# A hybrid attention and MLP layer on one core: four up-projection blocks computed in two halves of 256 rows, with two later products placed between the halves

## The chip, the cores and the metric

The kernel runs on one core of a Trainium2 chip. A core has a matrix engine (TensorE, PE in the views), a vector engine (DVE), a scalar engine (ACT), a general engine (GpSimd, POOL) and a queue engine for transfers (SP). TensorE writes its results into eight banks of accumulator memory, and DVE and ACT read them from there. The metric is the device time of one execution in microseconds (us); lower is better.

## The reference

One layer with 512 rows (positions) of width 1024: two attention mixers, an output projection added to the input, then a normalised MLP with squared ReLU. The change lies where the output projection ends and the MLP begins:

```python
mix = jnp.concatenate([rms_norm(o_a, grp_norm_mla[l]), rms_norm(o_b, grp_norm_nsa[l])], axis=-1)
x = x + mix @ w_o[l]
h2 = rms_norm(x, ln2_g[l])
x = x + jnp.square(jax.nn.relu(h2 @ w_up[l])) @ w_down[l]
```

with `D_MODEL = 1024`, `SEQ = 512`, `D_FF = 4096`, everything in float32.

## The kernel before

**Products in three parts.** A float32 product is computed from operands split in a high and a low half (`hi`, `lo`): for each chunk of 128 contraction columns TensorE runs hi times hi, hi times lo and lo times hi. ACT makes the high half with a copy (L965 for weights, L1284 for sums, L978 for turned rows), DVE makes the low half with a subtraction (L1393, L1881, L1407). A product that reads an operand has to wait for its low half.

**Rows and blocks.** The 512 rows are four tiles of 128, handled from tile 3 (last) to tile 0 (first). Tiles 2 and 3 are the late rows, tiles 0 and 1 the early ones. `D_FF` is 32 blocks of 128. The first four blocks (`up(f, ...)`, f from 0 to 3, `STARTED = 4`) are computed directly: 8 chunks of 3 matmuls for any set of rows, into one bank each. The other 28 blocks form 14 pairs (`PAIRS`). A pair is computed with a Strassen-like scheme of seven products of half size: "G3" and "G4" from the pair's own weights P (`own_products`), "B22" and "B11" from A (`sum_products`, which ends with the product "G1" from a difference of weights d), "G6" and "G7" from B (`last_products`). Each is 12 matmuls on 256 columns, so a pair has 84. The factors G are sums of quarters of the normalised rows; part a=1 (rows of tiles 1 and 3) can be formed before part a=0 (tiles 0 and 2). DVE forms them in `factor_sum`, and `factor_low` makes their low half.

**Order.** Each engine has its own queue, written out by hand in program order; semaphores connect them. TensorE ends the output projection with four pieces for tile 0 (`project_out(1, 0, c, j)`), goes on with the direct blocks (L2432 to L2434), in the middle of which it turns the last normalised tile (`turn_ln("ln2", 0)`, L2128), and then starts the pairs (L2502 to L2504). For tile 0 DVE adds the projection to `x` (L1810), ACT squares it (L1221), POOL takes the root (L922) and DVE scales (L1431, `ln_row`).

**Weights.** SP loads 512 KB pieces into three slots `raw` in the order up 0 to 3, P0, A0, P1, B0, A1, P2, B1, A2, P3 and so on (L727). A load waits until the piece three places earlier has been split (for a P piece: until the low half of its difference d, L1895, is made). The split halves live in five slots (`RING`); one is free once the product that reads it is done.

**Inside a pair.** In the loop over pairs ACT first splits P of pair p+2, then squares the diagonal blocks of p-1, then copies the A products (`keep(p)`, L1305). DVE then forms the cross part (`cross_out(p)`, L1904, behind `split_lo` of the same P piece), and `last_products(p)` waits for it, since it adds to the same bank. After that ACT squares the cross part and splits d of p+2, and DVE makes its low half, which frees the slot for P of p+3.

Of the kernel before, what the change touches and what calls it, by code (L numbers as in the profile page):

```python
# [325 lines left out]
def build(nc, a, out, known):  # L326
    with ExitStack() as ctx:
# [158 lines left out]
            return act_hi[:, k:k + 4, cols:cols + 2 * P], act_lo[:, k:k + 4, cols:cols + 2 * P]  # L486

        def g_part(g, a):
            return g_tmp[{"G1": 0, "G4": 1, "G7": 2, "G3": 3, "G6": 5 - a}[g]]

        def kept_rows(t, half):

# [456 lines left out]
        def _(act):  # L949
# [18 lines left out]
            def after(group):  # L968
                for n in SPLIT_AFTER.get(group, ()):
                    split_hi(n)  # L970
# [252 lines left out]
            def ln_his(t, halves=range(2)):  # L1223
                for half in halves:
                    to_hi(("ln2", t, half), act_hi[:, 4 * half:4 * half + 4, t * P:(t + 1) * P], 4, P)
# [89 lines left out]
            ln_his(1, [0])  # L1315
            to_hi(("mix", 1, 0), act_hi[:, 4:8, 0:P], 4, P)
            ln_his(1, [1])
            for g in ("G1", "G4", "G7"):
                factor_hi_of(g, 1)
            after(("wo", 1, 0, 0))  # L1320
            ln_square(0)
            after(("wo", 1, 0, 1))
            diff_hi(0)
            ln_his(0)
            factor_hi_of("G3", 1)
            for g in ("G4", "G1", "G7", "G3"):
                factor_hi_of(g, 0)
            for f in range(STARTED):
                key = ("up", f)
# [52 lines left out]
        def _(dve):  # L1382
# [469 lines left out]
            dve.wait_ge(*turned.at(("mix", 1, 2)))  # L1852
            dve.tensor_scalar(mix_row[:, 1, :], o_nsa[:, 0, :], rs_mix[:, NT:NT + 1], None, ALU.mult).then_inc(*mixed_last.mark())


            def factor_sum(g, a):

                late = lambda half: kept_rows(a + 2, half)
                early = lambda half: TD[bank_of("T", ("ln2", a, half))].rearrange("p (k s) -> p k s", k=4)
                dst = g_part(g, a)  # L1860
                if a == 0 and g != "G6":
                    dve.wait_ge(*g_lo.at((g, 1)))
                if g == "G1":
                    ins = dve.tensor_tensor(dst, early(0), late(1), ALU.add)
                elif g == "G3":
                    ins = dve.tensor_tensor(dst, late(0), late(1), ALU.subtract)
                elif g == "G4":
                    dve.tensor_copy(dst, early(0)).then_inc(*g_kept.mark(a))
                    dve.wait_ge(*g_kept.at(a))
                    ins = dve.tensor_tensor(dst, early(1), dst, ALU.subtract)  # L1870
                elif g == "G6":
                    ins = dve.scalar_tensor_tensor(dst, early(0), -1.0, late(0), ALU.mult, ALU.subtract)
                else:
                    ins = dve.scalar_tensor_tensor(dst, early(1), -1.0, late(1), ALU.mult, ALU.subtract)
                ins.then_inc(*g_sum.mark((g, a)))
# [46 lines left out]
            def row_diffs(i):  # L1922
# [2 lines left out]
                dve.tensor_tensor(quadrant((0, 1), i), quadrant((0, 0), i), quadrant((0, 1), i), ALU.subtract)  # L1925
                dve.tensor_tensor(quadrant((1, 0), i), quadrant((1, 0), i), quadrant((1, 1), i), ALU.subtract).then_inc(*uv_done.mark(i))

            ln_lows(1, "ln2", [0])
            mix_lows(1, 0)
            ln_lows(1, "ln2", [1])  # L1930
            for g in ("G1", "G4", "G7", "G6"):
                factor_sum(g, 1)
            residual(1, 0, 0)
            after(("wo", 1, 0, 0))
            residual(1, 0, 1)
            ln2_rows(0)
            after(("wo", 1, 0, 1))
            diff_of(0)
            for g in ("G4", "G1", "G7"):
                factor_low(g, 1)  # L1940
            diff_lo(0)
            ln_lows(0, "ln2")
            factor_sum("G3", 1)
            for g in ("G4", "G1", "G7"):
                factor_sum(g, 0)
            factor_low("G3", 1)
            factor_low("G4", 0)
            factor_sum("G3", 0)
            factor_low("G1", 0)
            factor_low("G7", 0)  # L1950
            factor_low("G3", 0)
            factor_sum("G6", 0)
            after(("up", 1))
            diff_of(1)
# [135 lines left out]
        def _(pe):  # L2090
# [316 lines left out]
            def project_out(g, t, c, j):  # L2407
# [15 lines left out]
                elif t == WO_LAST[g]:  # L2423
                    used(ins, "wo", i)

            def up(f, cols, ks=range(KD)):

                dst = up_bank(f)[:, cols]
                h, l = piece("up", f)
                for k in ks:  # L2430
                    ws = slice(k * P, (k + 1) * P)
                    pe.matmul(dst, h[:, ws], act_hi[:, k, cols], start=k == 0, stop=False)  # L2432
                    pe.matmul(dst, h[:, ws], act_lo[:, k, cols], start=False, stop=False)  # L2433
                    ins = pe.matmul(dst, l[:, ws], act_hi[:, k, cols], start=False, stop=k == KD - 1)  # L2434
                return ins
# [3 lines left out]
            for n in range(last + 10):  # L2439
                if n == N_MLA:  # L2440
                    pe.wait_ge(*dve_step.at(("turned", NORMS[-1])))
                if n < last:
                    if UNITS[n] == ("cmp", NT - 1, 0):
                        pe.wait_ge(*dve_step.at("k_cmp"))
                    score_unit(n)
                if n < N_MLA:
                    for r, key in enumerate(ROWS):
                        here = [i for i in range(4) if unit_of(r, i) == n]
                        if here:
                            project(*key, here)  # L2450
                if n in TURN_AT:
                    turn_heads(*TURN_AT[n])
                compress(n - N_MLA)
                if n - 4 >= 0 and n - 4 < last:
                    if not paired(out_of(n - 4)):
                        mix_unit(n - 4)
                    elif last_of_four(n - 4):
                        for k in four_of(n - 4):
                            mix_pair(k)
                if n - 2 >= 0 and n - 2 < last:  # L2460
                    turn_unit(n - 2)
                if n - 6 in LAST_PAIRED:
                    turn_out(LAST_PAIRED[n - 6])
                if n - 4 in NORM_AT:
                    turn_nsa(NORM_AT[n - 4])
                if n in MIX_TURN:
                    turn_mix(1, MIX_TURN[n])
                for job in WO_AT.get(n - N_MLA, ()):
                    project_out(*job)
                for t in (3, 2):  # L2470
                    if n - N_MLA == LN2_AT[t][2]:
                        turn_ln("ln2", t, kind="D")
                if n == last + 6:

                    pe.wait_ge(*turn_lo.at(("ln2", 2, 1)))
                    up(0, slice(2 * P, SEQ))
                    up(1, slice(2 * P, SEQ), range(KD // 2))


            turn_ln("ln2", 1)  # L2480
            turn_mix(1, 0)
            up(1, slice(2 * P, SEQ), range(KD // 2, KD))
            for c in range(2):
                for j in range(2):
                    project_out(1, 0, c, j)
            pe.wait_ge(*turn_lo.at(("ln2", 1, 1)))
            up(0, slice(P, 2 * P))
            up(1, slice(P, 2 * P))
            up(2, slice(P, SEQ))
            turn_ln("ln2", 0)  # L2490
            up(3, slice(P, SEQ))
            pe.wait_ge(*turn_lo.at(("ln2", 0, 1)))
            for f in range(STARTED):
                up(f, slice(0, P)).then_inc(*dense_done.mark(("up", f)))


            def pair_product(dst, w, g, start=True, onto=False):

# [8 lines left out]
            def own_products(p):  # L2507

                x_ = pair_banks(p)[0]
                if p == 0:  # L2510
                    for g in ("G3", "G4"):
                        pe.wait_ge(*g_lo.at((g, 0)))
                    pe.wait_ge(*x2_done.at((1, 0, 1)))
                elif p == 1:
                    pe.wait_ge(*relu_done.at(1))
                else:
                    pe.wait_ge(*pair_out.at(("diagonal", p - 2)))
                h, l = piece("P", p)
                pair_product(x_[:, 0:2 * P], (h[:, 512:1024], l[:, 512:1024]), "G4")
                pair_product(x_[:, 2 * P:4 * P], (h[:, 0:512], l[:, 0:512]), "G3", start=False, onto=True).then_inc(*dense_done.mark(("P", p)))  # L2520

            def sum_products(p):

                _, z_, w_ = pair_banks(p)
                if p >= 2:
                    pe.wait_ge(*pair_out.at(("first", p - 2)))
                h, l = piece("A", p)
                pair_product(z_[:, 0:2 * P], (h[:, 0:512], l[:, 0:512]), "B22")
                pair_product(z_[:, 2 * P:4 * P], (h[:, 512:1024], l[:, 512:1024]), "B11").then_inc(*dense_done.mark(("A", p)))
                if p == 0:  # L2530
                    pe.wait_ge(*g_lo.at(("G1", 0)))
                    pe.wait_ge(*g_sum.at(("G6", 0)))
                pe.wait_ge(*lo_done.at(("d", p)))
                pair_product(w_, d_halves[p % 2], "G1").then_inc(*dense_done.mark(("D", p)))
# [53 lines left out]
                    elif t == 1:  # L2588
                        ins.then_inc(*job_used.mark(d))

            own_products(0)
            for p in range(PAIRS):
                sum_products(p)
                if p + 1 < PAIRS:
# [85 lines left out]
```

## Time and profile before

| quantity | value |
|---|---|
| time, median of 3 runs | 645.41 us (645.12 to 646.32) |
| profiled execution: span from the first to the last instruction | 643.3 us |
| median of the runs less that span | 2.1 us |
| TensorE busy | 632.1 us (98%) |
| VectorE busy | 497.3 us (77%) |
| ScalarE busy | 399.1 us (62%) |

The profiled execution is known by its span alone; its device time isn't listed apart. Times in the views count from the first instruction of that execution. The direct blocks behind the output projection take from 321.09 to 346.36 us, the pairs from there to about 487 us, and the down projection follows.

### The profile page before, as it was taken

The numbers are of one execution on the slowest core, as the hardware profiler recorded it, in microseconds if no ns is written. First come the engines' busy times: TensorE is split into PE (matmuls) and PEld (weight loads), VectorE is DVE, ScalarE is ACT, GpSimd is POOL, SyncE is SP. The second block draws the span as 40 slices with busy tenths as digits, with TensorE's granted clock in tenths as the row PEclk, the third lists the DMA queues.
The fourth block names the chain that finished last, engine by engine and source line by source line (L and its number), as shares of the span: only waits on it lengthen the run. The fifth ranks groups of instructions, "written<-read, shape, count | busy, mean of one in ns | idle before, by whom it ended". The sixth has DMA issues, their size and how long they took to land.

```text
span 643.3 us, 11728 instructions
## 1 busy us (share of the span) xinstructions
PE 632.1 (98%) x4153; PEld 560.3 (87%) x4153; DVE 497.3 (77%) x913; ACT 399.1 (62%) x791; POOL 171.9 (27%) x236
## 2 busy tenths in 40 slices
PE   7999999999999999999999999999999999999998
PEld 4999788887789888887999999999998788888886
DVE  6665766589887878897885787777768999897676
ACT  6864675567897647657447666756647555664561
POOL 5656656434412202212110011110111221222200
DMA  9871729998988955995372687788877899999984
GB/s 337 311 268 71 261 72 356 290 292 207 263 255 274 343 178 173 286 288 106 67 198 99 170 230 213 195 230 196 214 179 168 201 245 224 225 239 269 261 258 150
DMA packets 34507, 142.50 MB, mean 222 GB/s; under 512 B 5159, under 2 KB 5543, under 8 KB 33488
## 3 DMA queue, kind: packets, MB, share of 16 engines
q1 hardware_dynamic: 22688, 83.72, 37.4%
q0 software_dynamic: 10208, 34.88, 29.8%
q10 hardware_dynamic: 1552, 23.14, 9.6%
q8 instruction: 34, 0.56, 0.3%
q14 instruction: 25, 0.20, 0.1%
HBM read 139.57 MB, written 65.06 MB: 318 GB/s over the span
## 4 chain that ended last, share of the span: by engine, by line
PE 91%; DVE 4%; ACT 2%; issue 1%; DMA 1%; SPq 0%; ACTq 0%; DVEq 0%
PE bank L2108 15%; PE bank L2109 15%; PE bank L2110 15%; PE bank L2502 7%; PE bank L2504 7%; PE bank L2503 7%; PE bank L2128 7%; PE bank L2337 3%; PE bank L2280 2%; PE bank L2319 2%; PE bank L2434 2%; PE bank L2433 2%; PE bank L2432 2%; PE bank L2291 1%; PE bank L2292 1%
## 5 line engine op out<-in xcount | busy, mean ns | idle before, releaser
L868 POOL DMA_DIRECT2D down_sums<-w_down x64 | 50.0, 781 | 235.0 <-PE bank L2504 143.0
L1393 DVE TENSOR_TENSOR w_lo<-raw,w_hi 128x1024 fp32r<-128x1024 f32 (+3 forms) x70 | 80.9, 1169 | 26.5 <-ACT w_hi L965 26.1
L2108 PE MATMUL bank<-w_hi,act_hi 128*128 128x512 f32 (+3 forms) x224 | 89.2, 398 | 3.2 <-DVE w_lo L1393 3.0
L965 ACT ACTIVATE w_hi<-raw 128x1024 fp32r<-128x1024 f32 (+3 forms) x70 | 68.1, 991 | 34.1 <-DMA raw<-w_pairs 27.3
L2109 PE MATMUL bank<-w_lo,act_hi 128*128 128x512 f32 (+3 forms) x224 | 79.7, 356 | 0.0
L2110 PE MATMUL bank<-w_hi,act_lo 128*128 128x512 f32 (+3 forms) x224 | 79.7, 356 | 0.0
L1119 ACT ACTIVATE p_buf<-s_buf,stats 128x128 f32<-128x128 f32 (+3 forms) x96 | 53.8, 561 | 32.4 <-PE bank L2128 17.3
L1354 ACT ACTIVATE w_hi<-raw 128x1024 fp32r<-128x1024 f32 x31 | 32.8, 1058 | 35.7 <-DMA raw<-down_sums 18.1
L2108 PE MATMUL bank<-w_hi,s_all 128*128 128x512 f32 x140 | 54.6, 390 | 0.0
L2109 PE MATMUL bank<-w_lo,s_all 128*128 128x512 f32 x140 | 54.5, 389 | 0.0
L2110 PE MATMUL bank<-w_hi,s_all 128*128 128x512 f32 x140 | 54.5, 389 | 0.0
L2108 PEld LDWEIGHTS bank<-w_hi,act_hi 128*128 128x128 f32 x224 | 42.1, 188 | 12.7 <-issue 5.3
L2502 PE MATMUL bank<-g_all,w_hi 128*128 128x256 f32 x168 | 47.6, 283 | 0.0
L2504 PE MATMUL bank<-act_hi,w_lo 128*128 128x256 f32 x168 | 47.5, 283 | 0.0
L2503 PE MATMUL bank<-act_lo,w_hi 128*128 128x256 f32 x168 | 47.5, 283 | 0.0
L2504 PE MATMUL bank<-g_all,w_lo 128*128 128x256 f32 x168 | 47.5, 283 | 0.0
L2503 PE MATMUL bank<-g_all,w_hi 128*128 128x256 f32 x168 | 47.5, 283 | 0.0
L2502 PE MATMUL bank<-act_hi,w_hi 128*128 128x256 f32 x168 | 47.5, 283 | 0.0
L2109 PEld LDWEIGHTS bank<-w_lo,act_hi 128*128 128x128 f32 x224 | 42.3, 189 | 5.9 <-issue 1.2
L2110 PEld LDWEIGHTS bank<-w_hi,act_lo 128*128 128x128 f32 x224 | 42.1, 188 | 5.4
L1991 DVE TENSOR_TENSOR w_lo<-raw,w_hi 128x1024 fp32r<-128x1024 f32 x31 | 37.8, 1220 | 10.5 <-ACT w_hi L1354 10.5
L2128 PE MATMUL bank<-consts,p_buf 128*128 128x128 f32 x248 | 45.0, 279 | 1.0 <-ACT m_k L1068 0.3
(317 smaller groups left out, 1833.6 us busy)
## 6 DMA issues: line engine op xcount, KB each, us to landing
down_sums<-w_down ACTq DMA_DIRECT2D x32, 512.0 KB, 6.3
down_sums<-w_down POOLq DMA_DIRECT2D x64, 256.0 KB, 5.9
raw<-down_sums SPq DMA_DIRECT2D x32, 512.0 KB, 5.3
up_sums<-w_pairs POOLq DMA_DIRECT2D x28, 512.0 KB, 9.8
raw<-up_sums SPq DMA_DIRECT2D x28, 512.0 KB, 4.8
raw<-weights SPq DMA_DIRECT2D x26, 512.0 KB, 5.7
up_sums<-w_pairs SPq DMA_DIRECT2D x16, 512.0 KB, 6.6
raw<-w_down SPq DMA_DIRECT2D x16, 512.0 KB, 5.3
```

Of the source, the lines that this page charges most:

```text
L868: pool.dma_start(sums_dram[k, rows_], a["w_down"][SUMS[m][1], step, rows_], accum_op=ALU.add, max_dma_last_dim=4096).then_inc(*sum_added[k ...
L965: ins = act.activation(hi[:, 0:width], raw[:, n % RAW, 0:width], ACT.Copy)
L1119: act.activation(p_buf[:, n % 2, 0:nk], s_buf[:, n % 2, 0:nk], ACT.Exp, scale=-1.0, bias=neg_max[:, m:m + 1], accum_out=den[:, d:d + 1]).t ...
L1393: ins = dve.tensor_tensor(lo[:, 0:width], raw[:, n % RAW, 0:width], hi[:, 0:width].bitcast(F32), ALU.subtract)
L1991: dve.tensor_tensor(lo, src, hi.bitcast(F32), ALU.subtract).then_inc(*lo_done.mark(JOBS[d]))
L2108: pe.matmul(dst, a_h, w_h, start=start, stop=False, skip_group_check=onto)
L2109: pe.matmul(dst, a_h, w_l, start=False, stop=False, skip_group_check=onto)
L2110: return pe.matmul(dst, a_l, w_h, start=False, stop=stop, skip_group_check=onto)
L2128: ins = pe.transpose(bank[0:m, i * step:i * step + k], tile, ident[0:k, 0:k])
L2502: pe.matmul(dst, h[:, k * P:(k + 1) * P], g_h[:, k, :], start=start and k == 0, stop=False, skip_group_check=onto)
L2503: pe.matmul(dst, h[:, k * P:(k + 1) * P], g_l[:, k, :], start=False, stop=False, skip_group_check=onto)
L2504: ins = pe.matmul(dst, l[:, k * P:(k + 1) * P], g_h[:, k, :], start=False, stop=k == KD // 2 - 1, skip_group_check=onto)
```

## The change

The four direct blocks are computed in two halves of 256 rows. Before, blocks 0 and 1 had rows 256 to 511, then 128 to 255, then 0 to 127, and blocks 2 and 3 had rows 128 to 511, then 0 to 127. After, each has rows 256 to 511 and then 0 to 255. Between the halves stand two products of pair 0, "G3" and "B22"; its "G4" and "B11" come behind the second halves. "G3" opens the bank that "G4" then adds to. So that "G3" and "B22" have their operands, the sums for "G3" (both parts) and the splits of up 2, up 3, P0 and A0 move up in the queues of ACT and DVE, part a=0 of "G3" gets a buffer of its own, and the difference of P0 and the other factors move down.

```diff
@@ g_part
-            return g_tmp[{"G1": 0, "G4": 1, "G7": 2, "G3": 3, "G6": 5 - a}[g]]
+            return g_tmp[{"G1": 0, "G4": 1, "G7": 2, "G3": 5 - 2 * a, "G6": 5 - a}[g]]
@@ scalar engine
-            for g in ("G1", "G4", "G7"):
+            for g in ("G3", "G1", "G4"):
                 factor_hi_of(g, 1)
-            after(("wo", 1, 0, 0))
+            split_hi(PIECE_AT["up", 2])
+            factor_hi_of("G7", 1)
+            split_hi(PIECE_AT["up", 3])
             ln_square(0)
-            after(("wo", 1, 0, 1))
+            split_hi(PIECE_AT["P", 0])
+            factor_hi_of("G3", 0)
+            split_hi(PIECE_AT["A", 0])
+            ln_his(0)
             diff_hi(0)
-            ln_his(0)
-            factor_hi_of("G3", 1)
-            for g in ("G4", "G1", "G7", "G3"):
+            for g in ("G4", "G1", "G7"):
                 factor_hi_of(g, 0)
@@ vector engine, factor_sum
-                if a == 0 and g != "G6":
+                if a == 0 and g in ("G1", "G4", "G7"):
                     dve.wait_ge(*g_lo.at((g, 1)))
+                if (g, a) == ("G6", 0):
+                    dve.wait_ge(*g_lo.at(("G3", 0)))
@@ vector engine, the order
+            factor_sum("G3", 1)
             ln_lows(1, "ln2", [0])
             mix_lows(1, 0)
             ln_lows(1, "ln2", [1])
             for g in ("G1", "G4", "G7", "G6"):
                 factor_sum(g, 1)
+            split_lo(PIECE_AT["up", 2])
             residual(1, 0, 0)
-            after(("wo", 1, 0, 0))
             residual(1, 0, 1)
+            split_lo(PIECE_AT["up", 3])
+            factor_low("G3", 1)
+            factor_sum("G3", 0)
             ln2_rows(0)
...
@@ tensor engine
             for c in range(2):
                 for j in range(2):
                     project_out(1, 0, c, j)
-            pe.wait_ge(*turn_lo.at(("ln2", 1, 1)))
-            up(0, slice(P, 2 * P))
-            up(1, slice(P, 2 * P))
-            up(2, slice(P, SEQ))
+            up(2, late_rows)
+            up(3, late_rows, range(KD // 2))
             turn_ln("ln2", 0)
-            up(3, slice(P, SEQ))
-            pe.wait_ge(*turn_lo.at(("ln2", 0, 1)))
-            for f in range(STARTED):
-                up(f, slice(0, P)).then_inc(*dense_done.mark(("up", f)))
+            up(3, late_rows, range(KD // 2, KD))
...
+            def first_own_products(late):
+
+                x_, z_, _ = pair_banks(0)
+                h, l = piece("P", 0)
+                if late:
+                    pe.wait_ge(*x2_done.at((1, 0, 1)))
+                    pe.wait_ge(*g_lo.at(("G3", 0)))
+                    pair_product(x_[:, 2 * P:4 * P], (h[:, 0:512], l[:, 0:512]), "G3")
+                    h, l = piece("A", 0)
+                    pair_product(z_[:, 0:2 * P], (h[:, 0:512], l[:, 0:512]), "B22")
+                else:
+                    pe.wait_ge(*g_lo.at(("G4", 0)))
+                    pair_product(x_[:, 0:2 * P], (h[:, 512:1024], l[:, 512:1024]), "G4", start=False, onto=True).then_inc(*dense_done.mark(("P", 0)))
...
-            own_products(0)
+            first_own_products(True)
+            for t in (1, 0):
+                pe.wait_ge(*turn_lo.at(("ln2", t, 1)))
+            for f in range(STARTED):
+                up(f, early_rows).then_inc(*dense_done.mark(("up", f)))
+            first_own_products(False)
```

On TensorE, behind the output projection: one row stands here for the first matmul of each block of 12 or 24, with what that matmul waits for (`apart_hi` holds block 0, `act_hi` and `act_lo` the normalised rows, `g_all` the sums, `d` the difference). This is the order before.

```order
1458 L2432 MATMUL bank<-act_hi,apart_hi 128x128 [waits lo_done,turn_lo]
...
1506 L2432 MATMUL bank<-act_hi,w_hi 128x384 [waits lo_done]
...
1530 L2128 MATMUL bank<-consts,ln_row 128x128 [waits g_sum,scaled]
...
1558 L2432 MATMUL bank<-act_hi,apart_hi 128x128 [waits lo_done,turn_lo]
...
1654 L2502 MATMUL bank<-g_all,w_hi 128x256 [waits x2_done,lo_done,g_lo]
...
1738 L2502 MATMUL bank<-act_hi,w_hi 128x256 [waits pair_out,lo_done,g_lo]
```

And this is the order now, with the same start.

```order
1458 L2439 MATMUL bank<-act_hi,w_hi 128x256 [waits lo_done]
...
1494 L2133 MATMUL bank<-consts,ln_row 128x128 [waits g_sum,scaled]
...
1510 L2503 MATMUL bank<-g_all,w_hi 128x256 [waits g_lo,x2_done,lo_done]
...
1522 L2503 MATMUL bank<-act_hi,w_hi 128x256 [waits lo_done]
...
1534 L2439 MATMUL bank<-act_hi,apart_hi 128x256 [waits lo_done,turn_lo]
...
1630 L2503 MATMUL bank<-g_all,w_hi 128x256 [waits g_lo,lo_done]
...
1690 L2503 MATMUL bank<-act_hi,w_hi 128x256 [waits pair_out,lo_done,g_lo]
```

The first matmul of `last_products(0)` moves from row 1738 to row 1690, 48 matmuls fewer; the transposes of tile 0 move from row 1530 to row 1494; all direct blocks now have 256 columns.

On DVE, from the last sum of part a=1 to the low halves of the last turned tile. Before:

```order
540 L1872 SCALAR_TENSOR_TENSOR g_tmp_130<-bank,bias 128x512
541 L1810 TENSOR_TENSOR x<-bank,x 128x512 [waits x2_done,dense_done]
542 L1393 TENSOR_TENSOR w_lo<-raw,w_hi 128x1024 [waits hi_done] x2
543 L1810 TENSOR_TENSOR x<-bank,x 128x512 [waits x2_done,dense_done]
544 L1431 SCALAR_TENSOR_TENSOR ln_row<-x,stats,gain_ln_101 128x1024 [waits turned,rsqrt_done]
545 L1393 TENSOR_TENSOR w_lo<-raw,w_hi 128x1024 [waits hi_done] x2
546 L1888 TENSOR_TENSOR raw<-raw 128x512 [waits lo_done]
```

Now:

```order
541 L1876 SCALAR_TENSOR_TENSOR g_tmp_130<-bank,bias 128x512
542 L1396 TENSOR_TENSOR w_lo<-raw,w_hi 128x1024 [waits hi_done]
543 L1813 TENSOR_TENSOR x<-bank,x 128x512 [waits x2_done,dense_done] x2
544 L1396 TENSOR_TENSOR w_lo<-raw,w_hi 128x1024 [waits hi_done]
545 L1885 TENSOR_TENSOR g_all<-g_tmp_129,g_all 128x4x128 [waits g_hi]
546 L1870 TENSOR_TENSOR g_tmp_131<-n_q 128x512
547 L1434 SCALAR_TENSOR_TENSOR ln_row<-x,stats,gain_ln_101 128x1024 [waits turned,rsqrt_done]
548 L1396 TENSOR_TENSOR w_lo<-raw,w_hi 128x1024 [waits hi_done]
549 L1885 TENSOR_TENSOR g_all<-g_tmp_131,g_all 128x4x128 [waits g_hi]
550 L1396 TENSOR_TENSOR w_lo<-raw,w_hi 128x1024 [waits hi_done]
551 L1410 TENSOR_TENSOR act_lo<-bank,act_hi 128x4x128 [waits turn_hi] x2
```

The second addition to `x` stands ahead of the split of up 3 instead of behind two splits, `ln_row` has the two operations of "G3" ahead of it, and the last turned tile now comes before the difference (L1888) and the other low halves of the sums. From the first direct block that ACT squares on, the queues of ACT and DVE are the same as before.

## Rows read from the trace of the kernel before

**Rows 1.** The page: busy time by engine, chain that ended last; mean clock.
```profile
PE 632.1 (98%) x4153; PEld 560.3 (87%) x4153; DVE 497.3 (77%) x913; ACT 399.1 (62%) x791; POOL 171.9 (27%) x236
...
PE 91%; DVE 4%; ACT 2%; issue 1%; DMA 1%; SPq 0%; ACTq 0%; DVEq 0%
...
core 0: 643.3 us, clock 1.000
```

**Rows 2.** Down projection: length, busy PE, PEld, DVE, ACT, POOL, clock, DMA share, GB/s.
```profile
487.00:560.00 73.00, 73.00 (x333) 60.45 (x332) 70.15 (x87) 44.44 (x59) 16.40 (x21) 1.00 0.88 221
```

**Rows 3.** Timeline of TensorE: start, duration, engine, line, operation, idle time before in brackets.
```profile
321.09 0.22 PE L2432 MATMUL bank<-act_hi,apart_hi 128*128 128x128 f32 x1
...
326.39 0.40 PE L2432 MATMUL bank<-act_hi,w_hi 128*128 128x384 f32 x1
...
330.65 1.03 PE L2128 MATMUL bank<-consts,ln_row 128*128 128x128 f32 x8
331.44 0.42 PE L2432 MATMUL bank<-act_hi,w_hi 128*128 128x384 f32 x1
...
346.36 0.33 PE L2502 MATMUL bank<-g_all,w_hi 128*128 128x256 f32 x1
...
356.49 0.28 PE L2502 MATMUL bank<-act_hi,w_hi 128*128 128x256 f32 x1
```

**Rows 4.** The longest wait of TensorE for a split, near the start.
```profile
12.24 0.41 PE L2108 MATMUL bank<-w_hi,act_hi 128*128 128x384 f32 x1 [1.43 <-DVE w_lo L1393]
```

**Rows 5.** Timeline of ACT, then DVE, then SP around the end of the output projection.
```profile
317.99 1.23 ACT L1284 ACTIVATE g_all<-g_tmp 128x512 fp32r<-128x512 f32 x2 [0.69 <-DVE g_tmp L1870]
...
320.20 2.36 DVE L1393 TENSOR_TENSOR w_lo<-raw,w_hi 128x1024 fp32r<-128x1024 f32 x2 [0.46 <-ACT w_hi L965]
322.48 0.68 DVE L1810 TENSOR_TENSOR x<-bank,x 128x512 f32<-128x512 f32 x1
325.02 1.28 DVE L1431 SCALAR_TENSOR_TENSOR ln_row<-x,stats,gain_ln 128x1024 f32<-128x1024 f32 x1 [1.86 <-POOL stats L922]
...
329.10 1.89 DVE L1881 TENSOR_TENSOR g_all<-g_tmp,g_all 128x512 fp32r<-128x512 f32 x3
...
331.91 1.29 DVE L1407 TENSOR_TENSOR act_lo<-bank,act_hi 128x512 fp32r<-128x512 f32 x2 [0.32 <-ACT act_hi L978]
...
321.46 0.33 SPq L727 DMA_DIRECT2D raw<-up_sums  x1
```

**Rows 6.** Timeline of ACT, DVE and SP from direct block 2 to later cross parts.
```profile
343.88 0.60 ACT L1331 ACTIVATE a_all<-bank 128x512 f32<-128x512 f32 x1 [0.47 <-PE bank L2434]
...
351.27 1.06 ACT L965 ACTIVATE w_hi<-raw 128x1024 fp32r<-128x1024 f32 x1 [1.46 <-DMA raw<-w_pairs]
...
347.26 0.68 DVE L1895 TENSOR_TENSOR d<-raw,d 128x512 fp32r<-128x512 f32 x1
...
352.36 1.22 DVE L1393 TENSOR_TENSOR w_lo<-raw,w_hi 128x1024 fp32r<-128x1024 f32 x1 [2.33 <-ACT w_hi L965]
...
354.71 0.68 DVE L1904 TENSOR_TENSOR a_all<-bank,spare 128x512 f32<-128x512 f32 x1
...
384.23 0.69 DVE L1904 TENSOR_TENSOR a_all<-bank,spare 128x512 f32<-128x512 f32 x1 [0.44 <-ACT spare L1305]
...
347.97 0.33 SPq L727 DMA_DIRECT2D raw<-w_pairs  x1
```

**Rows 7.** Loads and their us to landing: at 321.46, 322.59, 387.52, 396.72.
```profile
raw<-up_sums SPq DMA_DIRECT2D x1, 512.0 KB, 3.2
...
raw<-w_pairs SPq DMA_DIRECT2D x1, 512.0 KB, 5.9
...
raw<-w_pairs SPq DMA_DIRECT2D x1, 512.0 KB, 3.1
...
raw<-w_pairs SPq DMA_DIRECT2D x1, 512.0 KB, 4.4
```

More of the change, by code:

```diff
@@ L1932, in _ @@
                 factor_sum(g, 1)
+            split_lo(PIECE_AT["up", 2])
             residual(1, 0, 0)
-            after(("wo", 1, 0, 0))
             residual(1, 0, 1)
+            split_lo(PIECE_AT["up", 3])
+            factor_low("G3", 1)
+            factor_sum("G3", 0)
             ln2_rows(0)
-            after(("wo", 1, 0, 1))
+            split_lo(PIECE_AT["P", 0])
+            factor_low("G3", 0)
+            split_lo(PIECE_AT["A", 0])
+            ln_lows(0, "ln2")
+            for g in ("G4", "G1", "G7"):
+                factor_low(g, 1)
             diff_of(0)
             for g in ("G4", "G1", "G7"):
-                factor_low(g, 1)
+                factor_sum(g, 0)
             diff_lo(0)
-            ln_lows(0, "ln2")
-            factor_sum("G3", 1)
             for g in ("G4", "G1", "G7"):
[L1945 to L1951, printed above, removed]
+                factor_low(g, 0)
             factor_sum("G6", 0)
@@ L2424, in project_out @@
                     used(ins, "wo", i)
+            late_rows, early_rows = slice(2 * P, SEQ), slice(0, 2 * P)
             def up(f, cols, ks=range(KD)):
@@ L2475, in _ @@
                     pe.wait_ge(*turn_lo.at(("ln2", 2, 1)))
-                    up(0, slice(2 * P, SEQ))
-                    up(1, slice(2 * P, SEQ), range(KD // 2))
+                    up(0, late_rows)
+                    up(1, late_rows, range(KD // 2))
             turn_ln("ln2", 1)
             turn_mix(1, 0)
-            up(1, slice(2 * P, SEQ), range(KD // 2, KD))
+            up(1, late_rows, range(KD // 2, KD))
             for c in range(2):
@@ L2509, in own_products @@
                 x_ = pair_banks(p)[0]
[L2510 to L2514, printed above, removed]
+                if p == 1:
                     pe.wait_ge(*relu_done.at(1))
@@ L2527, in sum_products @@
                 h, l = piece("A", p)
-                pair_product(z_[:, 0:2 * P], (h[:, 0:512], l[:, 0:512]), "B22")
+                if p:
+                    pair_product(z_[:, 0:2 * P], (h[:, 0:512], l[:, 0:512]), "B22")
                 pair_product(z_[:, 2 * P:4 * P], (h[:, 512:1024], l[:, 512:1024]), "B11").then_inc(*dense_done.mark(("A", p)))
```

## The prediction

> **What bounds the kernel now.** The page first: TensorE is busy for 632.1 of 643.3 us, and the chain that ended last lies on it for 91% [rows 1]. Then the timeline of TensorE around the change: from the first direct block behind the output projection (321.09) to the first product of pair 0 (346.36) no row carries an idle time, and from 346.36 to the first matmul of `last_products(0)` (356.49) none either [rows 3]. The stretch at 487 to 560 has TensorE busy for 73.00 of 73 us [rows 2]. So a matmul taken out here is worth its full time at the end, until something that TensorE waits for comes too late. In the down projection DVE is nearest to that, with 70.15 of 73 us [rows 2].
>
> What a matmul costs is its distance to the next, not its shown duration. With 128 columns, 48 take 326.39 - 321.09 = 5.30 us, 0.110 each. With 256 columns, 84 take 356.49 - 346.36 = 10.13 us, 0.1206 each. Twice the columns cost a tenth more [rows 3].
>
> **Matmuls removed.** Before, 25.27 us lie between 321.09 and 346.36: 48 matmuls of 128 columns, 48 of 384, 8 transposes (0.79 us, 330.65 to 331.44) and 96 of 128 columns [rows 3]. The same work is now 144 matmuls of 256 columns and the transposes: 144 x 0.1206 + 0.79 = 18.2 us. The four products of pair 0 that are moved (48 matmuls) keep their shape. **Saved: 7.1 us**, to which I hold within 0.2.
>
> The Trainium skill, "TensorE: Matmul & The Clock Gate", section "Back-to-back issue gap", speaks against this: it gives the isolated gap as columns over 2.4 GHz plus 2.5 ns, 56 ns for 128 and 109 ns for 256. By that rule equal columns cost equal time, and 48 fewer matmuls would save 0.12 us. Here the measured 0.110 and 0.121 us of [rows 3] decide otherwise, for a stream in which every matmul has its own weights.
>
> **New wait 1, the transposes of tile 0.** I lay the new DVE queue out with the old distances: 0.60 us for an operation on 512 columns (1.89 for three, overlapped), 1.14 for a low half of 1024 columns, 1.2 for `ln_row`, 1.04 for a high half [rows 5, 6]. ACT finishes the high half of G4 at 318.5, the one of up 2 at 319.6, so its low half is made by 320.8 (needed at 321.1). The second addition to `x` starts at 321.35, when its product is out, instead of 322.48. Before, `ln_row` came 2.54 us behind it (322.48 to 325.02); now it could start at 323.9, but the low half of up 3 (to 323.1) and two operations of G3 (to 324.3) stand ahead of it. It ends at about 325.6. TensorE wants it behind 36 matmuls, at 321.09 + 4.34 = 325.4. **Wait: 0.3 us** (0 to 0.8); the upper end is a late `x` by half a microsecond.
>
> **G3 and B22, costed at nothing.** TensorE reaches G3 at 325.7 + 0.8 + 1.45 = 328.0. DVE then has behind `ln_row` the low half of P0 (326.6), that of G3 part 0 (327.3), of A0 (328.4) and the two of tile 0 (329.6). G3 is covered by 0.7 us, B22 (at 329.5) by 1.0, the early rows (at 331.0) by 1.3. A0 depends on a load that starts once up 2 is split: at 321.46 before, 320.9 now, with 3.2 us to landing [rows 5, 7], so 324.1, while ACT wants it at 325. If it took as long as the load of P1 that follows it (5.9 us, beside POOL's additions) [rows 7], A0 would land at 326.8 and its low half be made by 329.1, which costs nothing still. The difference of P0 comes later, about 335.2 for its low half; B0's load then lands by 339 to 340, and ACT wants it at 340.9. If that cover went, the next wait would grow by the lateness one for one. The pool is the same: its additions of weights in this stretch hang on the root of tile 0, one microsecond earlier. POOL and SP get no new instructions; SP's order is unchanged.
>
> **New wait 2, `last_products(0)`.** This is the one that the saving itself makes. The chain that feeds it starts at the end of direct block 2: ACT squares it (343.88), splits B0 and the difference of P1; DVE makes the low half of that (347.26); that frees the slot, SP loads P2 (347.97); ACT splits P2 when it lands (351.27), and only then copies A's products; DVE, behind the low half of P2 (352.36) and two low halves of G6, forms the cross part (354.71, 0.68 long) [rows 6]. From 343.83, where block 2 ends, to 355.39 these are 11.6 us, of which none is spared: the instructions and the load are the same. TensorE started `last_products(0)` at 356.49, so 1.1 us of cover remained [rows 3, 6].
>
> Between the end of block 2 and `last_products(0)` TensorE had 24 matmuls of 128 columns and 84 of 256: 24 x 0.110 + 10.13 = 12.8 us. Now it has 24 + 12 + 12 + 12 + 24 = 84 of 256 columns, 10.1 us, since G3 and B22 are already done. The chain needs 11.6: **wait 11.6 - 10.1 = 1.5 us, with 0.1 for the signal 1.6.** ACT is in time for block 2: by the same layout it squares block 0 at 335.2, because the factors stand ahead of it, block 1 at 336.9, splits P1 to 339.1, and block 2 ends at 339.7. Lower bound 1.2 (the load in 3.1 instead of 3.3), upper 2.8 (the load in 4.4) [rows 6, 7].
>
> **Later pairs.** The chain turns from cross part to cross part through the load of the next P. From 354.71 to 384.23 it took three turns, 9.84 us each; TensorE needs 84 x 0.120 = 10.1 for a pair [rows 3, 6]. So cover grows again by 0.24 us a pair, but starts now at nothing, and one turn with a long load (4.4 against 3.1 in the pair loop) exceeds 10.1 [rows 7]. **I add 0.3 us** (0 to 1).
>
> **Sum.** -7.1 + 0.3 + 1.6 + 0.3 = -4.9 us. The profiled span is 643.3; the new one 638.4. The median of the runs lies 2.1 above the span, and I carry that over: **640.5 us**. The down projection is fed by chains that all start from TensorE's own progress, so it shifts as a whole.
>
> **The rivals.**
> - *The cover holds.* If the chain to the cross part finishes sooner than I lay it out, only wait 1 is left: 7.1 - 0.3 = 6.8 saved, 638.6. For it: TensorE shows no wait there now. Against it: the 11.6 us are made of fixed work and one load, and the shortest load seen takes off just 0.2 [rows 6, 7]. Chance 0.13.
> - *More waits in front.* The layout of DVE has 0.7 to 1.3 us of cover at G3, B22 and the early rows. One operation out of place, or A0 landing after 327, moves the block by 1 to 2 us, and B0 adds its own. Saved 2 to 4, about 642.4. Chance 0.14.
> - *Slower: the pair loop becomes bound by its loads.* With no cover left, each of the 11 turns behind the first costs TensorE what it lasts over 10.1. The turns average 9.84; to lose the 4.9 us they have to be 0.24 + 0.45 = 0.7 us longer each, which is every P load at 4.4 where 3.1 to 4.4 alternate [rows 6, 7]. To be slower by over 0.2% (1.3 us) they have to be 0.8 longer, 647 or more. For it: loads, POOL's additions for the down projection and the waits of TensorE now meet at other moments. Against it: a later load also moves away from the addition that begins with the A products. Chance 0.03.
> - *No change.* The rule of equal columns, or a down projection bound by DVE at 96% of a stretch, where an early start would be given back. The first gives 645.3, against [rows 3]. The second gives about 645, against a TensorE that is busy for all 73 us there [rows 2]. Chance 0.04.
> - The clock: it is 1.000 over the whole run, also behind the wait of 1.43 us near the start [rows 1, 4]. Wait 2 is about as long, so I cost it at nothing; no row has the lower level, and it is part of the slower case.
>
> **How the numbers follow.** My forecast, 4.0 to 5.9 us saved, has chance 0.66: 639.5 to 641.4 with 640.5 as its middle. The range takes in the kept cover (638.6 less 0.2) and the nearer half of the front waits: 638.4 to 642.3. About 1.3 us or 0.2% is what a measurement of this kernel can tell from no change. Faster by more: 0.66 + 0.13 + 0.13 of the front waits = 0.92. Same: 0.04 and a rest of the others, 0.05. Slower: 0.03.
>
> **What the profile would show.** The stretch behind the output projection has 24-matmul blocks of 256 columns 2.9 us long, and no block of 128. The transposes of tile 0 have an idle time of about 0.3 us from `ln_row` ahead of them. The first matmul of `last_products(0)` has one of about 1.6 us from the cross part (or from DVE at that line), and starts near 351.3 instead of 356.49. Later pairs show at most a few tenths. Wrong would be: idle time ahead of G3, B22 or the early rows (the layout of DVE), more than 2.8 us ahead of `last_products(0)` (the load of B0 or P2), idle time in each pair, or a clock below 1.

## The result, and the profile after

The changed kernel takes 640.96 us (median of 5 runs, 640.50 to 642.52) against 645.41 us. The ratio is 0.9922 with a 95% interval of 0.9900 to 0.9944. The profiled execution has a span of 639.1 us. Predicted were 640.5 us with a range of 638.4 to 642.3.

The page of the changed kernel first: busy time by engine, then the chain that ended last. They answer to [rows 1].

```profile
PE 626.0 (98%) x4105; PEld 553.2 (87%) x4105; DVE 496.3 (78%) x913; ACT 400.0 (63%) x791; POOL 172.3 (27%) x236
...
PE 87%; DVE 5%; ACT 3%; DMA 3%; issue 2%; POOL 1%; SPq 0%; ACTq 0%; DVEq 0%; POOLq 0%
```

TensorE has 48 matmuls fewer (4105 against 4153) and is busy 6.1 us less, while the span is only 4.2 us shorter. The chain has moved 4 points from TensorE to DVE, ACT and DMA: something is now waited for.

The timeline of TensorE in the changed kernel shows where (L2439 to L2441 are the direct blocks, L2503 to L2505 the products of the pairs).

```profile
321.90 0.28 PE L2439 MATMUL bank<-act_hi,w_hi 128*128 128x256 f32 x1
...
326.10 0.28 PE L2441 MATMUL bank<-act_hi,w_lo 128*128 128x256 f32 x1
326.41 1.09 PE L2133 MATMUL bank<-consts,ln_row 128*128 128x128 f32 x8
327.26 0.36 PE L2439 MATMUL bank<-act_hi,w_hi 128*128 128x256 f32 x1
...
328.78 0.28 PE L2503 MATMUL bank<-g_all,w_hi 128*128 128x256 f32 x1
...
340.18 0.28 PE L2441 MATMUL bank<-act_hi,w_lo 128*128 128x256 f32 x1
340.30 0.28 PE L2439 MATMUL bank<-act_hi,w_hi 128*128 128x256 f32 x1
...
350.26 0.28 PE L2505 MATMUL bank<-g_all,w_lo 128*128 128x256 f32 x1
352.12 0.36 PE L2503 MATMUL bank<-act_hi,w_hi 128*128 128x256 f32 x1 [1.58 <-DVE a_all L1908]
```

Up to 350.26 no row of this part carries an idle time: G3 (328.78), B22 and the early rows (331.66) all find their operands. The transposes start 0.31 us after the matmul ahead of them (326.10 to 326.41); the timeline of before has 0.18 there (330.47 to 330.65). Then the first matmul of `last_products(0)` waits 1.58 us for the cross part. Its distance to the row before is 1.86 us, so the wait costs 1.74 in all.

The timelines of ACT, DVE and SP show the chain that ends there; they answer to [rows 6].

```profile
340.50 0.60 ACT L1334 ACTIVATE a_all<-bank 128x512 f32<-128x512 f32 x1 [0.67 <-PE bank L2441]
...
347.74 1.06 ACT L965 ACTIVATE w_hi<-raw 128x1024 fp32r<-128x1024 f32 x1 [1.11 <-DMA raw<-w_pairs]
348.70 0.58 ACT L1305 ACTIVATE spare<-bank 128x512 f32<-128x512 f32 x1
...
343.88 0.68 DVE L1899 TENSOR_TENSOR d<-raw,d 128x512 fp32r<-128x512 f32 x1
...
348.83 1.22 DVE L1396 TENSOR_TENSOR w_lo<-raw,w_hi 128x1024 fp32r<-128x1024 f32 x1 [1.98 <-ACT w_hi L965]
349.97 1.29 DVE L1885 TENSOR_TENSOR act_lo<-g_tmp,act_hi 128x512 fp32r<-128x512 f32 x2
351.18 0.68 DVE L1908 TENSOR_TENSOR a_all<-bank,spare 128x512 f32<-128x512 f32 x1
...
344.59 0.33 SPq L727 DMA_DIRECT2D raw<-w_pairs  x1
```

From the end of direct block 2 (340.45) to the end of the cross part (351.86) these are 11.4 us. Step for step it is the chain of before; what shrank is the time in which TensorE could work past it.

The part of the program ahead of the change takes up to 1.8 us longer in one profile than in another, and the change doesn't touch it. So I also compare one stretch inside the timelines: from the first matmul of `project_out(1, 1, 1, 0)`, 8 us ahead of the first instruction that the change moves (DVE's sum for G3, at 313.84) and 16 us ahead of the first changed matmul, to the first matmul of the down projection (the first that reads `s_all`). These are its two ends, first in the kernel before, then in the changed one.

```profile
304.71 0.48 PE L2108 MATMUL bank<-w_hi,act_hi 128*128 128x512 f32 x1
...
484.64 0.40 PE L2108 MATMUL bank<-w_hi,s_all 128*128 128x512 f32 x1
```

```profile
305.49 0.48 PE L2113 MATMUL bank<-w_hi,act_hi 128*128 128x512 f32 x1
...
480.34 0.40 PE L2113 MATMUL bank<-w_hi,s_all 128*128 128x512 f32 x1
```

That is 179.93 us before and 174.85 after, 5.08 saved. From the same first matmul of the down projection to the last matmul of the program it is 155.6 us before and 155.8 after: the down projection shifts as a whole. The stretch begins 0.78 us later in the changed kernel's profile, which is why the spans differ by 4.2 only. Of this, 0.58 us is one wait of TensorE for DVE near 145 us, far ahead of the change: 0.34 us in the profile of before, 0.92 in this one. It isn't the change's doing: experiments 3 and 7, which change nothing ahead of it either, begin the stretch at 304.65 and 304.47, like the kernel before.

### The profile page after: what moved, and what is told of

It reads as the page before. It is cut to its first block, busy times and chain, and to the rows that moved or that the text cites. A ratio compares the mean times of both kernels' runs of the same rounds, so it can differ in the third digit from the quotient of the medians.

```text
span 639.1 us, 11631 instructions
## 1 busy us (share of the span) xinstructions
PE 626.0 (98%) x4105; PEld 553.2 (87%) x4105; DVE 496.3 (78%) x913; ACT 400.0 (63%) x791; POOL 172.3 (27%) x236
## 4 chain that ended last, share of the span: by engine, by line
PE 87%; DVE 5%; ACT 3%; DMA 3%; issue 2%; POOL 1%; SPq 0%; ACTq 0%; DVEq 0%; POOLq 0%
PE bank L2113 15%; PE bank L2115 15%; PE bank L2114 15%; PE bank L2503 7%; PE bank L2505 7%; PE bank L2504 7%; PE bank L2133 7%; PE bank L2342 3%; PE bank L2285 2%; PE bank L2324 2%; DVE w_lo L1396 1%; PE bank L2296 1%; PE bank L2297 1%; DMA raw<-weights 1%; PE bank L2378 1%
## 5 line engine op out<-in xcount | busy, mean ns | idle before, releaser
L2503 PE MATMUL bank<-act_hi,w_hi 128*128 128x256 f32 x168 | 47.6, 283 | 1.6 <-DVE a_all L1908 1.6
L2505 PE MATMUL bank<-act_hi,w_lo 128*128 128x256 f32 x168 | 47.6, 283 | 0.0
L2505 PE MATMUL bank<-g_all,w_lo 128*128 128x256 f32 x168 | 47.6, 283 | 0.0
L2503 PE MATMUL bank<-g_all,w_hi 128*128 128x256 f32 x168 | 47.6, 283 | 0.0
```

Source lines behind the costliest of these rows:

```text
L2503: pe.matmul(dst, h[:, k * P:(k + 1) * P], g_h[:, k, :], start=start and k == 0, stop=False, skip_group_check=onto)
L2505: ins = pe.matmul(dst, l[:, k * P:(k + 1) * P], g_h[:, k, :], start=False, stop=k == KD // 2 - 1, skip_group_check=onto)
```

## The experiments

The table gives, for all runs, the median of the timed runs, the stretch just named, and what idle time TensorE shows in it behind the output projection. The numbered paragraphs follow it.

| kernel | median us | stretch us | idle time in it |
|---|---|---|---|
| before | 645.41 | 179.93 | none |
| changed | 640.96 | 174.85 | 1.58 at `last_products(0)` |
| 1 no fill | 641.71 | 174.87 | 1.60 at the early rows |
| 2 cross part first | 638.75 | 173.04 | none |
| 3 G6 early | 640.01 | 173.74 | 0.48 at `last_products(0)` |
| 4 before, cross part first | 645.55 | 179.94 | none |
| 5 no fill, cross part first | 640.29 | 174.86 | 1.59 at the early rows |
| 6 quarters | 648.52 | 182.96 | none |
| 7 changed, longer chain | 644.36 | 177.63 | 2.87 at `last_products(0)` |
| 8 before, longer chain | 646.26 | 180.46 | 0.29 at `last_products(0)` |
| 9 changed, again | 641.85 | 175.04 | 1.78 at `last_products(0)` |
| 10 cross part first, again | 638.99 | 173.20 | none |
| 11 rows first | 638.68 | 173.10 | none |

My theory is the one of the prediction: the shape of the direct blocks saves 7.1 us, and one wait, made by the chain to the cross part of pair 0, takes back 1.6. Rivals: the fill, not the shape, is what saves; the wait has another cause; what is taken out there comes back in later pairs.

**1. No fill.** G3 and B22 go behind the early halves.

```diff
-            first_own_products(True)
             for t in (1, 0):
                 pe.wait_ge(*turn_lo.at(("ln2", t, 1)))
             for f in range(STARTED):
                 up(f, early_rows).then_inc(*dense_done.mark(("up", f)))
+            first_own_products(True)
             first_own_products(False)
```

> The changed kernel with G3 and B22 of pair 0 put behind the early halves, just ahead of G4 and B11; everything else as changed. Theory (each engine queue laid out): what the fill wins in front it gives back at the first last_products. TensorE reaches the early rows 2.9 us sooner, while the low halves of tile 0 are made at 330.4 in the changed kernel's trace: a wait of about 1.7 us there. Then 108 instead of 84 matmuls of 256 columns lie between the end of direct block 2 and last_products(0), 13.0 us against a chain of 11.6, so the wait of 1.6 us there is gone. The two cancel: 641.0 us, within 0.4 of the changed kernel, no wait ahead of last_products(0). Rival (the fill is what saves): the time lost is that of work moved back, 2.9 us less what waits anyway, so 642 to 644. A third view (saving is all in the shape): the same time, by whatever waits.

Measured: 641.71 us (639.97 to 642.67), ratio 0.9929 (0.9910 to 0.9949); the stretch is 174.87 us, 0.02 from the changed kernel's. The timeline of TensorE has lost the wait at `last_products(0)` and has this one.

```profile
328.39 0.28 PE L2441 MATMUL bank<-act_hi,w_lo 128*128 128x256 f32 x1
330.27 0.36 PE L2439 MATMUL bank<-act_hi,apart_hi 128*128 128x256 f32 x1 [1.60 <-DVE act_lo L1410]
```

So the fill, as the changed kernel has it, is worth nothing: it covers 1.6 us in front, and the same two products are then missing from the cover of the cross part. The shape, with the queues of ACT and DVE as moved, gives the whole gain without it. That the two waits are equally long (1.58 and 1.60 us) is chance, since they end different chains; with other lengths the fill would have been worth their difference.

**2. Cross part first.** For pair 0, ACT copies A's products ahead of splitting P2, and DVE makes the low halves of G6 and forms the cross part ahead of P2's low half.

```diff
@@ scalar engine, loop over pairs
+                if p == 0:
+                    keep(p)
                 if p + 2 < PAIRS:
                     split_hi(PIECE_AT["P", p + 2])
...
-                keep(p)
+                if not (p == 0):
+                    keep(p)
@@ vector engine, loop over pairs
-                if p + 2 < PAIRS:
-                    split_lo(PIECE_AT["P", p + 2])
                 if p == 0:
                     factor_low("G6", 1)
                     factor_low("G6", 0)
+                if p == 0:
+                    cross_out(p)
+                if p + 2 < PAIRS:
+                    split_lo(PIECE_AT["P", p + 2])
...
-                cross_out(p)
+                if not (p == 0):
+                    cross_out(p)
```

> The changed kernel in which ACT, for pair 0 alone, copies A's products ahead of splitting P2, and DVE makes the low halves of G6 and forms the cross part ahead of the low half of P2. Theory (the wait of 1.6 us ahead of last_products(0) is the load of P2 and what stands behind it in two queues): the cross part is ready at about 348.6, TensorE wants it at 350.4, so no wait; all of it reaches the end: 639.3 us, 1.6 less than the changed kernel. Rival (the wait is the cross part's own, or another operand such as B0 is as late): still a wait of 1 us or more, 640.5 or above. Rival (given back later, since P3's chain is bound by loads): no wait at pair 0 but waits in later pairs that sum to about 1.6, 641.

Measured: 638.75 us (638.25 to 641.53), ratio 0.9897 (0.9875 to 0.9918); the stretch is 1.81 us shorter than the changed kernel's. Its DVE timeline:

```profile
346.07 1.29 DVE L1888 TENSOR_TENSOR act_lo<-g_tmp,act_hi 128x512 fp32r<-128x512 f32 x2
347.27 0.69 DVE L1911 TENSOR_TENSOR a_all<-bank,spare 128x512 f32<-128x512 f32 x1
348.32 1.23 DVE L1399 TENSOR_TENSOR w_lo<-raw,w_hi 128x1024 fp32r<-128x1024 f32 x1 [0.36 <-ACT w_hi L965]
```

The cross part (347.27) now stands ahead of P2's low half (348.32) and is done at 347.96, 1.7 us ahead of TensorE, which starts `last_products(0)` at 349.68. No wait appears in a later pair. The wait was the place behind the load of P2 in two queues, and nothing gives it back.

**3. G6 early.** Only the two low halves of G6 move ahead of the low half of P2, into the 1.98 us in which DVE idles for it (the row at 348.83 above).

> The changed kernel with only the two low halves of G6 moved on DVE ahead of the low half of P2, into the 2 us in which DVE idles until P2 is split. Theory: takes 1.2 us off the chain and nothing else: the wait ahead of last_products(0) falls from 1.6 to 0.4 us, time 639.8. Rival (load alone sets the cross part): wait and time as in the changed kernel, 641.0.

Measured: 640.01 us (639.03 to 640.92), ratio 0.9906 (0.9888 to 0.9925); stretch 173.74, 1.11 less than the changed kernel. The wait on TensorE:

```profile
350.16 0.36 PE L2503 MATMUL bank<-act_hi,w_hi 128*128 128x256 f32 x1 [0.48 <-DVE a_all L1908]
```

1.2 us were taken off the chain, and 1.1 came out at the end.

**4. The same reordering in the kernel before.** The edit is that of experiment 2.

> The kernel before with the same reordering for pair 0 as in the second run. Theory: before, the cross part was 1.1 us ahead of its reader, so nothing is won: 645.4 us within 0.4, and no idle time on TensorE around the cross part in either. Rival (the order of those queues costs time by itself, by traffic or by holding banks): over 0.5 us faster than 645.4.

Measured: 645.55 us, ratio 0.9993 (0.9975 to 1.0012), stretch 179.94 against 179.93. With 1.1 us of cover the order of these queues was free. The edit is worth 1.8 us only once 7 us have gone elsewhere.

**5. No fill, cross part first.** The edits of 1 and 2 together.

> The second run's kernel (cross part of pair 0 first) without the fill: G3 and B22 behind the early halves. Theory: without the wait at last_products(0) the fill is worth the wait that it covers in front, so this is slower than the second run by the 1.7 us idle ahead of the early rows: 640.5 us; that wait shows and no other. Rival (the fill is worth nothing, or cross-first and no fill save the same microsecond twice): the same time as the second run, 638.8.

Measured: 640.29 us (640.21 to 641.31), stretch 174.86. Without the wait at the cross part the fill is worth 1.82 us (174.86 - 173.04); with it, nothing (experiment 1). The two waits stand in for each other. With neither fill nor reordering the stretch is 174.87 us (experiment 1); the fill alone takes off 0.02 (the changed kernel), the reordering alone 0.01 (this one), both together 1.83 (experiment 2). The 1.59 us at the early rows are the ones of experiment 1.

**6. Quarters.** Experiment 2's kernel with the early halves cut in two.

```diff
-                up(f, early_rows).then_inc(*dense_done.mark(("up", f)))
+                up(f, slice(P, 2 * P))
+                up(f, slice(0, P)).then_inc(*dense_done.mark(("up", f)))
```

> The second run's kernel with the early half of each direct block cut into two of 128 columns; all else the same, so the columns are equal and 96 matmuls more are issued. Theory (a 128-column matmul costs 0.110 us and a 256-column one 0.1206): 24 x (2 x 0.110 - 0.1206) = 2.4 us a block, 9.5 us in all, 648.3 us. Rival (equal columns cost equal time, 2.5 ns a matmul, the Trainium skill's page TensorE: Matmul & The Clock Gate, section Back-to-back issue gap): 0.2 us more, 639.0.

Measured: 648.52 us (647.92 to 652.30), ratio 1.0046 (1.0029 to 1.0063). The stretch grows by 9.92 us for 96 more matmuls over equal columns, against 9.5 expected and 0.2 by the rule of the isolated gap in the Trainium skill ("TensorE: Matmul & The Clock Gate", section "Back-to-back issue gap"). That rule does not hold for this stream, in which each matmul brings weights of its own. The same section of the Trainium skill gives the formula for the isolated gap alone, and says that in a stream of weight loads and matmuls both set the spacing; so it spoke less against the prediction than the prediction says.

**7. A longer chain in the changed kernel.** Two idle subtractions on DVE between the low half of P2 and those of G6; they write buffers that nobody reads any more.

```diff
                 if p == 0:
+                    for e in range(2):
+                        dve.tensor_tensor(g_tmp[e], g_tmp[2], g_tmp[2], ALU.subtract)
                     factor_low("G6", 1)
```

> The changed kernel with two idle subtractions of 512 columns on DVE (0.60 us each, into buffers that nobody reads) between the low half of P2 and the low halves of G6. Theory (no cover left, one for one): the wait ahead of last_products(0) grows from 1.6 to 2.8 us and later pairs still show none, time 642.2. Rival (DVE's place in the chain is not what is waited for): wait and time unchanged, 641.0.

Measured: 644.36 us (642.02 to 646.72), 2.2 us more than I expected. The wait itself grew as expected, from 1.58 to 2.87 us. This is TensorE's timeline from it on:

```profile
349.24 0.28 PE L2507 MATMUL bank<-g_all,w_lo 128*128 128x256 f32 x1
352.38 0.36 PE L2505 MATMUL bank<-act_hi,w_hi 128*128 128x256 f32 x1 [2.87 <-DVE a_all L1908]
...
352.97 0.42 PE L2506 MATMUL bank<-act_lo,w_hi 128*128 128x256 f32 x1
353.18 0.42 PE L2507 MATMUL bank<-act_hi,w_lo 128*128 128x256 f32 x1
```

The last two rows are not as I expected: from there on the matmuls are 0.213 us apart, not 0.120. Busy time by window in the same profile has the reason (length, PE, PEld, DVE, ACT and POOL busy, then the granted clock, DMA share, GB/s).

```profile
352.40:355.00 2.60, 2.60 (x14) 2.60 (x15) 1.73 (x5) 2.57 (x5) 0.00 (x0) 0.59 0.00 0
355.00:358.00 3.00, 3.00 (x22) 3.00 (x22) 2.91 (x3) 0.86 (x1) 0.72 (x1) 0.79 0.68 203
358.00:362.00 4.00, 4.00 (x36) 4.00 (x35) 2.45 (x4) 3.20 (x5) 0.83 (x2) 1.00 0.98 290
```

Shortly after the wait the clock fell to its lower level (1.2 GHz; a mean of 0.59 in 352.4 to 355.0), and at 356.2 it was back at 2.4. 15 matmuls took 3.20 us instead of 1.80: 1.4 us. With the 1.29 us of longer wait that is 2.7 of the 2.78 by which the stretch grew. 8 of the 10 timed runs of this kernel have a mean clock below 1.000, 2 do not, and those two took 642.46 and 642.02, where I expected 642.2. The mean clock of a run doesn't say where in the program it was low, and it is below 1.000 in 8 of the 27 runs of the kernel before in this series as well; but four runs here have 0.992 to 0.994, and no run of another kernel in the series has less than 0.995. So the chain is one for one, and a second price comes on top of it. Where it fell in the profile is shown; that it fell there in the timed runs too is likely, and not shown.

**8. The same longer chain in the kernel before.**

> The kernel before with the same two subtractions. Theory: the chain had 1.1 us of cover less the signal, about 0.9, so of the 1.2 us added only about 0.3 shows as idle time ahead of last_products(0): 645.7 us, against 1.2 more for the changed kernel. Rival (cover was never there or is much larger): 1.2 us of wait, or none.

Measured: 646.26 us (645.93 to 647.05), ratio 1.0007 (0.9994 to 1.0021); stretch 180.46, 0.53 more than before. The timeline:

```profile
356.82 0.36 PE L2504 MATMUL bank<-act_hi,w_hi 128*128 128x256 f32 x1 [0.29 <-DVE a_all L1904]
```

Of 1.2 us, 0.29 come out as idle time, 0.45 with what a restart costs, and 0.53 in the stretch. So the cover was 0.7 to 0.9 us; [rows 3, 6] give 1.1 us less the signal.

**9 to 11.** The changed kernel, experiment 2's, and a variant of it, together on one chip. In the variant DVE makes `ln_row` of tile 0 ahead of the sum for G3 part 0.

```diff
             factor_low("G3", 1)
-            factor_sum("G3", 0)
             ln2_rows(0)
+            factor_sum("G3", 0)
             split_lo(PIECE_AT["P", 0])
```

> The changed kernel itself, on one chip with the next two runs, so that they can be compared directly. Theory: 640.5 to 641.0 us, a wait of 1.6 us ahead of last_products(0) in the profile. Runs whose mean clock is below 1.000 should be longer than the others. Rival (the first measurement was lucky): 642 or more.

> The kernel of the second run again (cross part of pair 0 first), beside the changed kernel on one chip. Theory: 1.6 to 2.2 us less than the changed kernel, 638.7 us: the wait itself, and in some executions a piece more, if the wait lets the clock fall. Rival: the difference of the first comparison came from the chip, under 1 us here.

> The second run's kernel with ln_row of tile 0 ahead of the sum for G3 part 0 on DVE. Theory: ln_row starts at 324.7 instead of 325.1 in the changed kernel's times, so the wait of 0.2 us ahead of the transposes goes, and G3 still finds its low half made (0.7 us of cover): 0.2 us less than the run beside it, 638.5. Rival (G3's low half becomes late): a wait ahead of G3 and no gain.

Measured: 641.85 us (640.28 to 643.67), 638.99 (638.16 to 640.02) and 638.68 (638.41 to 640.59), with the kernel before at 646.50 in this series; ratios 0.9928 (0.9910 to 0.9946), 0.9885 (0.9868 to 0.9903) and 0.9894 (0.9876 to 0.9912). The cross part first beats the changed kernel by 2.9 us between medians and 2.1 between the fastest runs; the stretch says 1.84. That is more than the 1.6 to 2.2 expected for the medians; five of six runs of the changed kernel and two of four of the other had a mean clock below 1.000 here, so part of it is that. In the profile of the changed kernel the clock is low in a stretch near the start of the program and not behind the wait:

```profile
10.00:15.00 5.00, 4.74 (x19) 4.77 (x20) 5.00 (x5) 2.45 (x5) 5.00 (x4) 0.66 1.03 419
...
354.00:356.00 2.00, 2.00 (x19) 2.00 (x18) 1.13 (x2) 2.00 (x4) 0.00 (x0) 1.00 0.00 0
```

The variant gains 0.1 us in the stretch, less than the 0.16 by which the two profiles of experiment 2's kernel differ (173.04 and 173.20). It did not do what it was meant to: `ln_row` was to start 0.4 us earlier, and against the first matmul of the stretch it starts 0.08 us earlier, because now it waits for POOL's root.

```profile
324.19 1.28 DVE L1437 SCALAR_TENSOR_TENSOR ln_row<-x,stats,gain_ln 128x1024 f32<-128x1024 f32 x1 [0.45 <-POOL stats L922]
```

The distance ahead of the transposes is 0.29 us, against 0.34 in experiment 10. So what stands ahead of `ln_row` on DVE and the root are ready at about the same time, and moving one alone wins next to nothing.

The fastest kernel of this study is experiment 2's, with the variant equal to it: 638.8 us, 6.7 us under the kernel before, where the changed one has 4.5.

## Why the prediction was right

**The shape.** 7.1 us were predicted. Where no idle time is left (experiment 2) the stretch is 179.93 - 173.04 = 6.89 us shorter, with 0.1 to 0.2 lost at the transposes in it; so 7.0, within the 0.2 stated. Experiments 1 and 6 show that it is the shape: the gain stays without the fill, and 96 cuts cost 9.9 us.

**New wait 1.** 0.3 us were predicted; the distance ahead of the transposes is 0.31 us against 0.18, so 0.1. The term was mis-sized by 0.2. `ln_row` started 3.17 us behind the first direct block, where I had put 3.2 to 3.3, and ended 0.06 us before the transposes began. The cause was only half named: behind the operations of G3 on DVE the root on POOL is as late (experiment 11).

**G3 and B22 at nothing.** Right: no idle time at either, nor at the early rows. The load of A0 took 3.4 us. What I did not say is that this fill does not pay as long as wait 2 stands (experiment 1): I had costed it at nothing, and it is also worth nothing there.

**New wait 2.** 1.6 us were predicted, at `last_products(0)`, for the cross part. Measured: 1.58 of idle time, 1.74 with the restart, and 1.81 come back when it is taken away. Both the chain (11.4 us against 11.6) and TensorE's 84 matmuls are as laid out. That the size fits so well is partly luck. The load of P2 took 3.1 us instead of 3.3, which made the chain shorter. Against that, TensorE started 0.26 us behind the end of the cross part, where I had put 0.1 for the signal, and the chain begins 0.16 us behind the point from which TensorE's time counts (340.46 and 340.30), which I had left out: 11.40 + 0.26 + 0.16 - 10.08 = 1.74. With the load of before it would have been 1.9. The lower end of this term was not worked out either: the shortest load gives 1.4, not 1.2. Experiments 2 and 3 show that the load of P2 and what stands behind it make the wait, experiment 4 that it did not exist before, experiments 7 and 8 that the cover was 0.7 to 0.9 us and is now none.

**Later pairs.** 0.3 us were predicted, none was seen, so the term was too large by all of itself. The first five turns of the chain, from cross part to cross part, took 9.3, 10.1, 9.5, 9.2 and 9.8 us. The sixth took 10.3, over TensorE's 10.1, but the five before it had gained 2.4 us on TensorE's 5 x 10.08.

**The sum.** 7.0 - 0.1 - 1.8 = 5.1 against 4.9 predicted and 5.08 in the stretch. The median moved by 4.45 and in the later series by 4.65; between the two profiles it was the part ahead of the stretch that took 0.78 us back. The errors of the terms cancel in part: 0.2 us too much cost at the transposes and 0.3 at the later pairs, against 0.2 too little at wait 2 and 0.1 too much saving by the shape. The rivals "the cover holds", "more waits in front" and "no change" did not come.

**The clock.** I costed it at nothing for a wait of this length and put it in the tail. Both profiles of the changed kernel bear this out (1.00 behind the wait), and experiment 7 shows how near it was: 1.3 us more of wait brought 1.4 us more of slow matmuls. Whether a part of the timed runs of the changed kernel lose something there too isn't settled: one of the first five has a mean clock of 0.995 and is the longest (642.52), and one of the six of experiment 9 has 0.992 and is the longest there (643.67). But the kernel before, which has no such wait, has runs at 0.994 in that series too, and no profile of the changed kernel has the lower level behind the wait.

## What to carry to other kernels

When matmuls are taken out of a stretch that TensorE fills, look for the next chain whose start is inside that stretch and whose end TensorE reads, and subtract TensorE's new time from the chain's length: here 11.6 - 10.1. Filling one wait with work from further back removes that work from the cover of the next wait, so both have to be treated together: here either the fill or the reordering was worth 0 to 1.8 us, depending on the other. An operation that another engine is about to wait for should not stand behind a load of something needed a whole pair later.

## What the runs showed of the hardware

A wait of 2.87 us on TensorE was followed, 0.6 us after it resumed, by 3.2 us at the lower clock level, in which a matmul of 256 columns took 0.213 us instead of 0.120; waits of 1.58 and 1.78 us at the same place were not. In the start-up stretch from 10 to 15 us the mean clock is 0.66 in three of the thirteen profiles (experiments 1, 4 and 9) and 1.00 in the others, the first profile of the changed kernel among them, which is the code of experiment 9. In the three, TensorE was idle for 0.6 to 0.8 us, ran six matmuls, was idle for 1.5 and then found the lower level. In experiment 7 it was idle for 1.70 and 1.51 us around the same six matmuls and kept 1.00; so it isn't the length of these waits alone, and what decides isn't shown.

A matmul of 128 columns with weights of its own cost 0.110 us, one of 256 columns 0.1206 [rows 3]: the second 128 columns are all but free. Cutting 256 into 128 costs 0.10 us for each cut (9.92 us for 96 in experiment 6).
